# A decoder block on one core: tiles 5 and 7 of the third norm turned by VectorE instead of TensorE

### What does this kernel compute?

```python
    gate = jax.nn.sigmoid(rmsnorm(x, g_ple_gate[i]) @ w_ple_gate[i])   # x: 1024 x 1024, w_ple_gate: 1024 x 1024
    e = rmsnorm(p[i].astype(x.dtype) @ w_ple_up[i], g_ple_post[i])
    x = x + gate * e
return rmsnorm(x, g_final)
```

### What does the change do?

Tiles 5 and 7 are added to those that go through DRAM and VectorE (`DVE_TURNS`); tile 3 stays with TensorE. SyncE stores and loads them after tiles 4 and 6; VectorE turns tile 2m+3 after `even_low(m + 1)`. ScalarE scales tile 5 before the square of tile 6, and tile 7 right after tile 6. Tile 1's store is issued after half of tile 0's loads. `a21_copy(1)` and `gate_p5(0)` come before `gate_norm(4)`. GpSimd does the norm factor of tile 5 before the second `e_post`.

```diff
-        DVE_TURNS = (0, 1, 2, 4, 6)
+        DVE_TURNS = (0, 1, 2, 4, 5, 6, 7)
...
+        def xg_before(t):
+
+            return sum(k % 2 == t % 2 for k in DVE_TURNS[:DVE_TURNS.index(t)])
+
         def load_xg(queue, t, parts=range(P // SQ)):
-            queue.wait_ge(xn_stored[t % 2], DMA * (HT_MIX // 2 + t // 2 + 1))
+            queue.wait_ge(xn_stored[t % 2], DMA * (HT_MIX // 2 + xg_before(t) + 1))
...
             store_xg(0)
-            load_xg(sp, 0)
+            load_xg(sp, 0, range(0, 2))
             store_xg(1)
+            load_xg(sp, 0, range(2, 4))
             load_xg(sp, 1, range(0, 2))
             store_xg(2)
...
             store_xg(4)
             load_xg(sp, 4)
+            store_xg(5)
+            load_xg(sp, 5)
             next_e(3)
             next_e(4)
             store_out(0)
             store_out(1)
             store_xg(6)
             load_xg(sp, 6)
+            store_xg(7)
+            load_xg(sp, 7)
             next_e(5)
             next_e(6)
...
             e_post(0)
+            norm_3(5)
             e_post(1)
-            norm_3(5)
             norm_3(6)
...
             even_high(1)
+            a21_copy(1)
+            gate_p5(0)
             gate_norm(4)
-            gate_p5(0)
             square_e(0, 2 * TT + 5)
-            a21_copy(1)
             square_e(1, 2 * TT + 5)
...
             for i in (6, 5, 7, 3):
                 sum_high(1, i)
+            gate_norm(5)
             square_odd(6)
...
                 gate_u2(m)
-                gate_norm(2 * m + 3)
                 square_out(2 * m - 1)
                 sigmoid(0, c11_ok, QUADS + m + 1)
                 even_high(m + 1)
+                gate_p5(m)
                 if m == 1:
                     gate_norm(6)
-                gate_p5(m)
+                    gate_norm(7)
                 a21_copy(m + 1)
...
                 gate_part(m, 5)
-                if m < 3:
-                    turn(2 * m + 3, 2)
+                if m == 0:
+                    turn(3, 2)
                 gate_part(m, 7)
...
             def gate_turn(t):
-                dve.wait_ge(xn_in[t % 2], DMA * (P // SQ) * (HT_MIX // 2 + 2 * (t // 2 + 1)))
-                if t in (0, 1, 3):
-                    dve.wait_ge(ed_ok, {0: 24, 1: 26, 3: 28}[t])
+                dve.wait_ge(xn_in[t % 2], DMA * (P // SQ) * (HT_MIX // 2 + 2 * (xg_before(t) + 1)))
+                if t < 2:
+                    dve.wait_ge(ed_ok, 24 + 2 * t)
+                elif t % 2:
+                    dve.wait_ge(fa_lo, FA + 3 * (t // 2))
...
                 even_low(m + 1)
+                gate_turn(2 * m + 3)
                 gate_22(m)
                 sums(m + 1)
```

More of the change, by code:

```diff
@@ L1395, in gate_norm @@
                 act.wait_ge(rs_ok, n + 1)
-                if t in (5, 7):
+                if t == 5:
                     act.wait_ge(turned, turns(n - 1))
@@ L1413, in a21_copy @@
             def a21_copy(m):
-                if m < 1:
+                if m != 1:
                     act.wait_ge(xn_turned, dve_turns(2 * m + 1) + 1)
@@ L1692, in turn @@
                     if norm == 2 and j == 0:
[L1693 to L1696, removed]
+                        pe.wait_ge(ed_ok, 28)
                     for q in range(4):
```

### What did one profiled run look like?

One profiled execution on the slowest core, in us unless ns is written; L12 is line 12 of the kernel. 1 busy time (PEld: TensorE's weight loads), 2 busy tenths in 40 slices (PEclk: granted clock), 3 DMA queues, 4 the chain that ended last, 5 costly groups with the idle time before them and its releaser, 6 DMA issues.

```text
span 994.9 us, 12323 instructions
## 1 busy us (share of the span) xinstructions
PE 981.9 (99%) x4455; PEld 812.8 (82%) x4455; DVE 712.9 (72%) x981; ACT 458.4 (46%) x704; POOL 383.1 (39%) x288
## 2 busy tenths in 40 slices
PE   9999999999999999999999999999999999999996
PEld 7888888888888888888888888888888888887785
DVE  6899999997798355355354454443687888986997
ACT  7625347404364333333423333333445665676775
POOL 3445889710255544544444344351000000010855
PEclk9999999999999999999999999999999999999998
DMA  7620103659425134233233332313998687657432
GB/s 257 143 87 37 49 37 124 203 167 199 155 64 159 53 126 134 58 113 109 97 106 106 106 107 87 125 64 120 363 388 293 235 312 256 198 151 213 128 106 106
DMA packets 150494, 147.69 MB, mean 148 GB/s; under 512 B 52330, under 2 KB 106114, under 8 KB 150434
## 3 DMA queue, kind: packets, MB, share of 16 engines
q1 hardware_dynamic: 148176, 146.38, 46.0%
q10 hardware_dynamic: 2258, 0.53, 0.3%
HBM read 109.39 MB, written 37.49 MB: 148 GB/s over the span
## 4 chain that ended last, share of the span: by engine, by line
PE 91%; DVE 2%; DMA 2%; ACT 2%; issue 1%; SPq 1%; POOL 0%; ACTq 0%; POOLq 0%; DVEq 0%
PE ps L1650 30%; PE ps L1652 30%; PE ps L1651 30%; PE ps L1699 1%; DMA raw<-in_w_in 1%; ACT junk L1052 1%; DMA xg_scratch<-keep 1%; DMA keep<-xg_scratch 1%; SPq L531 1%; DVE ftmp L2511 0%; PE ps L1789 0%; PE ps L1779 0%; DVE spare L2027 0%; ACT ring_hi L1038 0%; DVE resid L2514 0%
## 5 line engine op out<-in xcount | busy, mean ns | idle before, releaser
L779 POOL TENSOR_SCALAR ss<-ss 128x1 f32<-128x1 f32 x38 | 15.1, 398 | 321.0 <-ACT junk L1052 301.8
L2121 DVE SCALAR_TENSOR_TENSOR ps<-resid,convw,ps 128x512 f32<-128x512 f32 x190 | 127.4, 751 | 0.0
L1650 PE MATMUL ps<-ring_hi,ring_lo 128*128 128x512 f32 x308 | 119.9, 389 | 0.1
L1652 PE MATMUL ps<-ring_hi 128*128 128x512 f32 x308 | 119.8, 389 | 0.0
L1651 PE MATMUL ps<-ring_lo,ring_hi 128*128 128x512 f32 x308 | 119.8, 389 | 0.0
L1650 PE MATMUL ps<-act_hi,bs_lo 128*128 128x512 f32 x240 | 93.5, 389 | 0.0
L1652 PE MATMUL ps<-act_hi,bs_hi 128*128 128x512 f32 x240 | 93.4, 389 | 0.0
L1651 PE MATMUL ps<-act_lo,bs_hi 128*128 128x512 f32 x240 | 93.4, 389 | 0.0
L2279 DVE TENSOR_TENSOR gtmp<-ps,gtmp 128x512 f32<-128x512 f32 x22 | 15.2, 691 | 95.5 <-PE ps L1652 95.5
L1038 ACT ACTIVATE ring_hi<-raw 128x512 fp32r<-128x512 f32 x89 | 52.0, 626 | 60.3 <-PE ps L1652 58.7
L785 POOL TENSOR_TENSOR wc_lo<-raw_b,wc_hi 128x1024 fp32r<-128x1024 f32 x22 | 55.6, 2527 | 48.9 <-ACT wc_hi L1038 47.7
(11 more groups left out here) (280 smaller groups left out, 2647.8 us busy)
## 6 DMA issues: line engine op xcount, KB each, us to landing
raw<-in_w_gate_up SPq DMA_DIRECT2D x44, 512.0 KB, 5.2
raw<-in_scratch SPq DMA_DIRECT2D x52, 256.0 KB, 3.2
raw<-in_w_down SPq DMA_DIRECT2D x52, 256.0 KB, 4.0
in_scratch<-in_s SPq DMA_DIRECT2D x44, 256.0 KB, 3.4
in_scratch<-gtmp SPq DMA_DIRECT2D x33, 256.0 KB, 2.4
keep<-in_w_down SPq DMA_DIRECT2D x32, 256.0 KB, 4.4
keep<-in_scratch SPq DMA_DIRECT2D x25, 256.0 KB, 3.6
resid<-in_x SPq DMA_DIRECT2D x8, 512.0 KB, 6.9
```

The lines of the kernel that those rows point to most:

```text
L779: pool.tensor_scalar(ss[:, n:n + 1], ss[:, n:n + 1], 1.0 / D, EPS, ALU.mult, ALU.add)\
L1650: pe.matmul(dst, w_lo_, m_hi, start=start, stop=False, skip_group_check=onto)
L1652: return pe.matmul(dst, w_hi_, m_hi, start=False, stop=stop, skip_group_check=onto)
L2121: dve.scalar_tensor_tensor(out=conv_c if k == last_odd else acc, in0=u_all[:, c, k + h * BANK:k + (h + 1) * BANK], scalar=convw[:, c * 32 ...
```

### How long did it take before?

| quantity | before |
|---|---|
| median of 3 runs | 996.18 us (995.67 to 996.95) |
| the profiled execution | 996.83 us, span 994.9 us |
| PE busy, share of the span | 981.9 us, 99% |
| DVE busy | 712.9 us, 72% |
| ACT busy | 458.4 us, 46% |
| POOL busy | 383.1 us, 39% |
| in 900 to 940 us: PE / DVE / ACT busy | 38.19 / 31.45 / 27.81 us |
| in 940 to 995 us: PE / DVE / ACT busy | 45.93 / 46.03 / 33.39 us |

### What was expected?

The prediction took TensorE to bound the gate stage, with VectorE just behind. It counted 1.4 us gained and 1.2 us lost, 0.2 us net, giving 996.0 us, range 993.8 to 997.6 us.

### Did it help?

The kernel now needs 0.63% more time.

| | before | after |
|---|---|---|
| median | 996.62 us (6 runs) | 1002.43 us (6 runs, 1002.05 to 1004.11) |
| ratio, 95% interval | | 1.0063 [1.0053, 1.0073] |
| the profiled execution | 996.83 us, span 994.9 us | 1004.11 us, span 1002.1 us |

The kernel became 5.8 us slower. The forecast was 996.0 us, in a range of 993.8 to 997.6 us. The profiled execution of after is the slowest of its six, so its trace has 7.2 us of extra span where the medians differ by 5.8 us. Of these 7.2 us, 0.71 us lie before the gate stage: VectorE's low part that starts at 882.90 us before starts at 883.61 us after.

A forecast was written before the change was run, and what follows sets the result against it.

The forecast's parts named there:

- What bounds the stage: Gate stage: TensorE busy nearly throughout, VectorE just behind, margin 0.67 us at the third pair; added turns 1.31 us each.
- The size of the later loss: Second pair's loop and a later one: VectorE's added turns delay ScalarE's copy, losing about 0.64 and 0.55 us.
- The early gain: Gate stage's start: tile 1's earlier store regains 0.7 us, earlier copy of tile 3's half 0.7 of 1.1 us.
- The strongest way to slower: Tile 7's load lands after VectorE reaches its turn, ScalarE's square waits too: 2 us stall, 998.3 us; slower 0.10.

The follow-up runs named there:

- the early part of the change alone: The kernel before with only tile 1's earlier store and the earlier `a21_copy(1)` and `gate_p5(0)`: 997.19 us, ratio 1.0009.

### Why was the prediction wrong?

The forecast was no change: 1.4 us gained in the first two pairs of tiles, 1.2 us lost in the later loops. Measured were 5.8 us lost. With the early part of the change alone the kernel took 0.9 us more, at the edge of its noise; that leaves about 4.9 us for the later loops. The traces put it a little differently, 0.5 us early and 6.0 us later, as the profiled execution of the changed kernel is a slow one.

**What bounds the stage: right.** The prediction said that VectorE is just behind TensorE, with 0.67 us of margin at the third pair, and that a turn of 1.31 us moved onto it would be lost rather than gained. That is what happened: `gate_11` (VectorE's first sum of a pair's products) of the third and fourth pair, which had waited 1.39 and 1.56 us for TensorE, now waits 0.74 us for ScalarE's copy, released by VectorE's residual sum.

**The size of the later loss: wrong, and this is the step that failed.** The prediction took 0.64 and 0.55 us, by adding the turn's 1.31 us to VectorE's loop and keeping every other duration and wait as it was. (By the same rows the second term would be 0.47 us: in the fourth pair the copy ended at 971.31 us and was used at 972.15.) The loops grew by 3.01 and 2.29 us, and the last stretch by 0.73 us. The main cause is that VectorE became the pace-setter of the stage, and its time is made not only of the turns but of its waits beside GpSimd. Five operations of VectorE with both inputs in SBUF grew by 4.1 us together in the two loops and the last stretch (pairs of low parts of the split fp32 operands, in each of which the first was held, from 1.30 to 2.72 and 2.32 us; gated products from 2.50 to 2.79, 1.87 to 2.47 and 1.71 to 2.50 us), because they met GpSimd's product of e with its gain, or met it earlier in its run. With that product cut to 32 of 1024 columns in both kernels, the change cost 3.0 us instead of 5.8 us. With the two added turns cut to 32 columns and all else kept, the kernel still took 1001.2 us, 1.2 us less than the 1002.4 us of the changed kernel; so the turns' own time is the smaller part. The kind of loss was foreseen; its size, 1.2 us against about 4.9, was not.

**The order on ScalarE: not looked at.** The scale of tile 7 was placed ahead of the copy for the third pair's sums, and waits for VectorE's turn of tile 5, which is new. It kept VectorE waiting 1.19 us. With the scale put two places later the kernel took 1001.0 us, 1.4 us less. The same wait held up GpSimd's product, which started at 942.98 us before and at 947.80 us after; with the scale later it started at 945.88 us, and still met VectorE's low parts.

**The early gain: it did not come.** The prediction had tile 1 arrive 2 us sooner and TensorE's 0.7 us stall vanish. The store of tile 1 did start sooner, by 3.0 us, but the rest of tile 0's loads now stand behind it, so tile 0 is turned 1.0 us later (896.17 before, 897.89 after, less the 0.71 us by which the changed kernel's trace is late before the stage begins). VectorE's turns of tiles 0 and 1, before and then after:

```profile
896.17 1.32 DVE L2426 STREAM_TRANSPOSE ps<-keep 128x512 f32<-128x512 f32 x2 [1.10 <-DMA keep<-xg_scratch]
905.12 1.32 DVE L2426 STREAM_TRANSPOSE ps<-keep 128x512 f32<-128x512 f32 x2 [1.81 <-DMA keep<-xg_scratch]
```

```profile
897.89 1.32 DVE L2435 STREAM_TRANSPOSE ps<-keep 128x512 f32<-128x512 f32 x2 [2.10 <-DMA keep<-xg_scratch]
906.48 1.32 DVE L2435 STREAM_TRANSPOSE ps<-keep 128x512 f32<-128x512 f32 x2 [2.44 <-DMA keep<-xg_scratch]
```

Half of tile 1's loads are issued by ScalarE, which does so only after tile 0 is turned: at 899.34 in place of 897.68 us. Tile 1 was turned at 906.48 in place of 905.12 us, 0.65 us later without the offset, and the stall became 1.3 us. The prediction called tile 0's delay bearable without following what it releases. The earlier copy for the second pair did let the sums begin 1.8 us sooner (918.43 us in place of 919.51, less the 0.71 us), but the low parts after them then waited 2.12 us for ScalarE instead of 0.62, and TensorE's wait for ScalarE's copy in this pair, of which 0.7 us were to come back, was 1.25 us in place of 1.11. With this early part alone the kernel took 997.19 us beside 996.32 us, so the forecast gain of 1.4 us is excluded; whether it is a loss is at the edge of the noise, and its cause is read from traces and was not tested piece by piece.

**The strongest way to slower: it did not act, but was close.** It was that tile 7's load lands after VectorE reaches its turn. (The 2 us of stall assumed for it, on top of the forecast of 996.0 us, make 998.0 us and not 998.3.) In the changed kernel VectorE came later still (966.80 us) and did not wait, and with the store of tile 7 put ahead of tile 6's loads the time was 1002.9 us, level with the 1002.4 us without that. With GpSimd's product cut, VectorE waited 1.25 us for that load, and with the added turns cut and tile 7's scale put later as well, 2.59 us. Only with the load chain shortened on top of these three did the kernel come to 994.4 us, level with the 994.8 us of the kernel before with the same product cut. It leaves out most of the product and of the two turns, so it is no better version, but it shows that the causes named here hold the loss between them.

**What stays open.** The shares don't simply add: 1.2, 4.6 and 1.4 us singly, but 4.4 us together until the load chain was shortened too. TensorE's clock fell for about 3 us after one wait of 3.1 us; VectorE's wait at the end of that chain was 0.72 us, and how much of the 5.8 us comes from the clock was not measured. Why the last load of tile 1 lands about 5 us after its issue in both kernels, although SyncE's half of the loads was issued about 2 us sooner in the changed one, was not tried.

### What carries over to other kernels?

Before work is moved from the bounding engine to the one just behind it, add up the second engine's whole loop, and treat its durations as movable: an operation that misses another engine's by a fraction of a microsecond may meet it once the loop shifts. Follow also what each new wait holds back in program order behind it; a scale whose result is stored only 7.5 us after its end can delay a copy and a square that set the pace. When several cuts together give no more than one of them, look for the next limit in the trace of the cut kernel, here a chain of stores and loads.

### What did the runs show of the hardware?

- VectorE's operations with two SBUF inputs were held until GpSimd's product of two SBUF tensors ended: a low part of 0.68 us took about 2.1 us, a gated product of 1.27 us up to 2.79 us. Those with one input in PSUM kept their 0.68 us beside it. With the product cut to 32 columns, low parts and gated products took 1.27 to 1.30 us throughout, where they had taken up to 3.5 us for a pair of low parts.
- After TensorE had stood idle for 3.1 us its granted clock was 0.56 and 0.58 in the next two stretches of 2 us, and its matmuls came 0.43 us apart instead of 0.23. Stretches of the kernel after: us; busy us of PE, PEld, DVE, ACT, POOL; granted clock, DMA share, GB/s:

```profile
954.00:956.00 2.00, 0.00 (x0) 0.00 (x0) 1.58 (x2) 0.91 (x3) 1.92 (x3) 1.00 0.81 282
956.00:958.00 2.00, 1.52 (x4) 1.27 (x5) 1.64 (x2) 1.37 (x3) 2.00 (x2) 0.56 0.21 33
958.00:960.00 2.00, 2.00 (x7) 1.56 (x6) 1.97 (x2) 0.00 (x0) 1.83 (x3) 0.58 0.56 88
960.00:962.00 2.00, 2.00 (x11) 1.64 (x10) 2.00 (x4) 1.01 (x2) 1.11 (x1) 1.00 0.70 109
```

The two stretches at 0.56 and 0.58 are means of the lower level, 1.2 GHz, with some of the upper, 2.4 GHz. The Trainium skill, "TensorE: Matmul & The Clock Gate", section "Part 1: The HAM clock gate (the "warmup" mystery)", says that of every eight clock pulses the gate lets through four or eight, never five, six or seven; the distances of 0.43 and 0.23 us agree with two levels. In the same loop VectorE waited 0.72 us for a norm factor that hung on these slow matmuls; where TensorE's longest wait was 1.5 us (tile 7's scale two places later), its granted clock was 1.00 from 954 to 960 us and VectorE had no such wait.
